# A decoder block with a gated delta rule on eight cores: another order at each head's start and in the first head

## The chip, the cores and the metric

The kernel runs on the eight cores of one Trainium2 chip. Each core has a matrix engine (TensorE, "PE" in the profile), VectorE ("DVE"), ScalarE ("ACT") and GpSimd ("POOL"), which run their own instruction lists and wait for one another at semaphores, and SyncE ("SP"), whose queue issues the DMAs. The metric is the device time in microseconds (us) of the slowest core. The profiled execution's slowest core was core 6, and every row below is of that core.

## The reference

One decoder layer over x of 1 x 1024 x 1024 in float32. One wide projection feeds a gated DeltaNet (8 heads of 128, short causal convolution over four taps, SiLU, chunked delta rule) and a stick-breaking attention (8 heads of 128). Their outputs are merged by sigmoid gates, and a gated MLP with a convolution of three taps and a final RMSNorm follow:

```python
h = rmsnorm(x, norm1_w) @ w_in
dn_qkv, dn_a, dn_b, dn_gate, sb_qkv, gate_logits = jnp.split(h, SPLIT_IDX, axis=-1)
dn_qkv = jax.nn.silu(causal_dwconv(dn_qkv, dn_conv_w))
dq, dk, dv = jnp.split(dn_qkv, 3, axis=-1)          # dq, dk: l2norm per head
beta = sigmoid(dn_b);  g = -exp(dn_A_log) * softplus(dn_a + dn_dt_bias)
# delta rule: S_t = e^g_t S + beta_t k_t (v_t - e^g_t S^T k_t)^T,  o_t = S_t^T q_t
o_dn = rmsnorm(gated_delta_rule(dq, dk, dv, g, beta), dn_norm_w) * silu(dn_gate)
# stick breaking: A[t,s] = beta[t,s] * prod_{s<j<t} (1 - beta[t,j]),  s < t
o_sb = stick_breaking_attention(sq, sk, sv)
x = x + (gA * (o_dn @ w_proj_dn) + gB * (o_sb @ w_proj_sb)) @ w_out
u = causal_dwconv(rmsnorm(x, norm2_w) @ ffn_w_up, ffn_conv_w)
x = x + (silu(gate) * up) @ ffn_w_down;  return rmsnorm(x, norm_f_w)
```

## The kernel before

**Tiling.** Each core owns 128 of the 1024 tokens. The recurrence and the attention look back over all earlier tokens, so each core works on a frame of 1024 tokens that ends with its own 128 and computes keys and values for the frame, and queries and gates for its own tokens alone. Nothing passes between cores.

**The heads' loop.** A head has four big units (`DN_K`, `DN_V`, `SB_V`, `SB_K`: a weight slice of 128 columns against the frame) and three own units (`DN_Q`, `DN_G`, `SB_Q`: against the own tokens). A big unit is two halves of 512 tokens, each of eight steps `k`, and a step is three matmuls: a float32 product is made of a high and a low part, `n_hi*w_hi + n_hi*w_lo + n_lo*w_hi` (L366). A unit's weights arrive in `w_raw`; ScalarE makes the high part (`split_hi`, L284), GpSimd the low part (`split_lo`, L290). VectorE reads a finished bank with the tokens' factors `rstd_rows` (L423) and runs the taps (L344).

The loop has 44 slots per head (`SLOTS`). In slot `t` of head `h`, each engine runs its lists of head `h` (attention, delta rule) and of head `h+1` (projection, convolution, `early`: keys' norms, decays, triangle). Head 0's projection has a loop of its own in front, where nothing but projection and `early` work runs: the first head below. The order on an engine is thus written by hand, in tables of slots: `TAP_SLOTS`, `Q_TAPS`, the SiLUs' slots, `TURN_SLOT` 31 (the keys' transposes, L493), `ROWS_SLOT` 36 (transposes that spread `rows` over a bank, L498), `Q_TURN_SLOT` 38.

**A head's delta rule.** Slot 1 spreads two columns of `rows` ("gq", L498). ScalarE makes `ck`, `kd`, `eg`, `decT` (L636), VectorE `decT` (L815) and from slot 2 the inverses of the diagonal 16x16 blocks (`vec_solve`, `join_blocks`, L787). They pass through DRAM: SyncE's queue writes the triangle (`triangle_to_rows`), reads it as rows, and at the end writes and reads the inverses (`inverse_to_columns`, `blocks_out`, `blocks_in`). Slots 12 to 17 join them by levels 4 to 6 on TensorE (P L567, X L570, Y L576), with copies by ScalarE and VectorE. Slots 18 to 41 walk the eight chunks of 128 (L587, L599; VectorE's `S`, L842). `V_TURN_SLOT` 7 holds the values' eight transposes on TensorE ("v0", "v1", L493) and ScalarE's eight scaled copies of them ("vb0", "vb1").

**SyncE's order** in a head: the weights of `DN_K`, `DN_V`, the own units (`load_own`, L310), then the triangle's DMAs of the head before, `SB_V`, the inverse's DMAs, `SB_K`. A load waits until its buffer is free.

**The first head** must first build its factors. Each of 16 pieces of x is squared, by ScalarE and GpSimd in turn, and TensorE sums the squares over partitions with a matmul by ones (`sum_squares`, L1163), spread behind the projection's steps by `between`; ScalarE takes roots, and `std_columns`, VectorE's reciprocal (L1328), `token_factors` and `factors` make the columns and rows. The small projection `AB` (decays and beta of all heads) goes behind the values' first eight steps, is read by VectorE into `ab_rows` (L1374) and turned at `AB_TURN` (23, L1213); softplus, `decays` (slot 32) and the running sums (`SUMS_SLOT` 31) follow.

**The last head.** From slot 9 of head 7 a second block of instructions, which all engines enter after the first has ended, runs the rest of that head with the merge gates' units (`gate_steps`, 128 steps at L331, each two matmuls in the trace, their weights loaded at L310 in a ring), then the merge, `w_out` and the MLP (L1542, L1554).

## Time and profile before

| | |
|---|---|
| median of the runs | 883.2 us |
| lowest, highest of the runs | 878.61, 983.95 us |
| the profiled execution | 878.53 us |
| its span on core 6, the slowest | 876.7 us |
| span of the eight cores | 869.9 to 876.7 us |
| busy PE, DVE, ACT, POOL | 822.3 (94%), 518.5 (59%), 383.0 (44%), 217.6 us (25%) |
| mean granted clock by core | 0.984 to 0.988 |
| DMA | 93.92 MB, mean 107 GB/s |

The span is from a core's first to last instruction; busy times are those of each engine's instructions. In the rows below, a window line has one stretch with the busy time and count of each engine in the order PE, PEld (weight loads), DVE, ACT, POOL. A timeline line begins with the start in us and the duration; then come engine, line of the kernel, operation, output<-inputs, shapes and the number of instructions put together. In square brackets is the idle time of that engine just before, with what ended it. "SPq" is SyncE's queue.

### The profile page before, as it was taken

To read this page: it belongs to the slowest core of one execution; us is meant where nothing else is said; L and a number is where in the kernel's file an instruction comes from. 1 tells how busy PE (TensorE), PEld (TensorE's weight loads), DVE (VectorE), ACT (ScalarE), POOL (GpSimd) and SP (SyncE) were. 2 spreads that over 40 slices of the span, in tenths; PEclk is the share of its full clock that TensorE was granted. 3 is DMA by queue.
4 is the path that set the end of the run, shared out by engine and by line. 5 is a ranking of instruction groups with operands and counts; after the bars stand their busy time and mean duration, and the time that the engine had idled before them with its cause. 6 is when DMAs were issued, how large, how long until landed. Compare 5 with 4: busy or idle time off the path is not lost. (4 is left out here: it accounts for less than half of the span.)

```text
span 876.7 us, 14176 instructions; the slowest of 8 cores (869.9 to 876.7 us)
## 1 busy us (share of the span) xinstructions
PE 822.3 (94%) x5408; PEld 697.9 (80%) x5408; DVE 518.5 (59%) x1126; ACT 383.0 (44%) x879; POOL 217.6 (25%) x182
## 2 busy tenths in 40 slices
PE   5878899999999999999999999999997999999997
PEld 3547688877887887788788778878886999999996
DVE  6343746485566648556664855666472422498886
ACT  6316533564454356446435644643562320323333
POOL 3611212131131213113121311312110100165654
PEclk9998899999999999999999999999998999999999
DMA  8400410211041021203102210411206829799993
GB/s 247 143 24 1 126 31 25 97 36 50 1 126 31 25 94 37 51 1 110 47 25 81 51 50 1 122 36 30 93 10 192 295 98 285 232 312 326 316 314 114
DMA packets 41554, 93.92 MB, mean 107 GB/s; under 512 B 21776, under 2 KB 24080, under 8 KB 35728
## 3 DMA queue, kind: packets, MB, share of 16 engines
q1 hardware_dynamic: 41488, 93.02, 34.6%
q8 instruction: 43, 0.70, 0.3%
q14 instruction: 23, 0.19, 0.1%
HBM read 91.43 MB, written 1.57 MB: 106 GB/s over the span
## 5 line engine op out<-in xcount | busy, mean ns | idle before, releaser
L366 PE MATMUL psum<-n_hi,w_hi 128*128 128x512 f32 x512 | 228.0, 445 | 18.9 <-DVE n_lo L1322 10.5
L366 PE MATMUL psum<-n_hi,w_lo 128*128 128x512 f32 x512 | 203.1, 397 | 0.0
L366 PE MATMUL psum<-n_lo,w_hi 128*128 128x512 f32 x512 | 202.9, 396 | 0.0
L290 POOL TENSOR_TENSOR w_lo<-w_raw,w_hi 128x1024 fp32r<-128x1024 f32 x31 | 75.2, 2426 | 256.0 <-ACT w_hi L284 238.6
L366 PEld LDWEIGHTS psum<-n_hi,w_hi 128*128 128x128 f32 x512 | 98.2, 192 | 38.5 <-issue 24.1
L366 PEld LDWEIGHTS psum<-n_hi,w_lo 128*128 128x128 f32 x512 | 97.4, 190 | 22.6
L366 PEld LDWEIGHTS psum<-n_lo,w_hi 128*128 128x128 f32 x512 | 98.5, 192 | 14.3 <-issue 2.6
L1542 PEld LDWEIGHTS psum<-scratch,ring 128*128 128x128 f32 x704 | 81.8, 190 | 2.0 <-issue 0.5
L1542 PE MATMUL psum<-scratch,ring 128*128 128x130 f32 x704 | 82.3, 275 | 0.3 <-DVE scratch L1688 0.3
L331 PE MATMUL psum<-n_own,wo 128*128 128x130 f32 (+1 forms) x544 | 71.1, 284 | 0.8 <-PEq L1038 0.8
L331 PEld LDWEIGHTS psum<-n_own,wo 128*128 128x128 f32 x544 | 67.4, 198 | 1.3 <-DVE nsk L423 0.9
L1692 DVE SCALAR_TENSOR_TENSOR scratch<-scratch,taps 128x128 f32<-128x128 f32 x88 | 64.1, 728 | 3.4 <-DVE scratch L1688 0.3
L636 ACT ACTIVATE vnew<-psum 128x128 f32<-128x128 f32 x64 | 18.2, 284 | 94.6 <-PE psum L587 94.5
L828 DVE COPY scratch<-psum 128x512 f32<-128x512 f32 x24 | 16.6, 692 | 69.7 <-PE psum L570 69.7
L837 DVE SCALAR_TENSOR_TENSOR rr<-psum,tab,scratch 128x128 f32<-128x128 f32 x56 | 19.5, 349 | 61.8 <-PE psum L581 61.8
L1529 POOL TENSOR_TENSOR w_lo<-ring,w_hi 128x1024 fp32r<-128x1024 f32 x15 | 36.2, 2414 | 76.1 <-ACT w_hi L1627 76.1
L636 ACT ACTIVATE R<-psum 64x256 f32<-64x256 f32 x48 | 18.2, 380 | 78.3 <-PE psum L567 78.0
L875 POOL TENSOR_TENSOR scratch<-scratch,level_mask 128x512 f32<-128x512 f32 x24 | 31.6, 1333 | 69.0 <-PE psum L567 58.7
L344 DVE SCALAR_TENSOR_TENSOR nv<-pre,cwt,nv 128x512 f32<-128x512 f32 x48 | 45.4, 945 | 1.1
L842 DVE SCALAR_TENSOR_TENSOR S<-S,tab,psum 128x128 f32<-128x128 f32 x48 | 16.5, 343 | 47.7 <-PE psum L599 47.7
L344 DVE SCALAR_TENSOR_TENSOR nk<-pre,cwt,nk 128x512 f32<-128x512 f32 x48 | 44.0, 917 | 0.4
L636 ACT ACTIVATE scratch<-psum,tab 128x128 f32<-128x128 f32 x128 | 34.7, 381 | 11.4 <-PE psum L493 11.4
(265 smaller groups left out, 1471.5 us busy)
## 6 DMA issues: line engine op xcount, KB each, us to landing
ring<-w_tail SPq DMA_DIRECT2D x45, 1024.0 KB, 7.3
wo<-w_own SPq DMA_DIRECT2D x34, 512.0 KB, 7.0
w_raw<-w_frame SPq DMA_DIRECT2D x32, 512.0 KB, 3.9
scratch<-x_t SPq DMA_DIRECT2D x16, 256.0 KB, 8.7
w_raw<-w_own SPq DMA_DIRECT2D x6, 512.0 KB, 6.6
blocks_out<-scratch SPq DMA_DIRECT2D x64, 8.0 KB, 1.5
scratch<-blocks_in SPq DMA_DIRECT2D x64, 8.0 KB, 2.0
x_own<-x_t SPq DMA_DIRECT2D x1, 520.0 KB, 13.9
```

Source lines behind the costliest of these rows:

```text
L290: pool.tensor_tensor(w_lo[U % 2][:, :, :], w_raw[U % 2][:, :, :], w_hi[U % 2][:, :, :].bitcast(F32), ALU.subtract).then_inc(lo_split, 1)
L331: mm = pe.matmul(own_bank(O, width), weights[:, k, :], act_rows[:, k, QOWN - width:QOWN], start=(k == 0), stop=(k == KB - 1))
L344: v.scalar_tensor_tensor(out=y, in0=x, scalar=w[:, DN_TAPS - 1 - j:DN_TAPS - j], in1=y, op0=ALU.mult, op1=ALU.add).then_inc(taps, 1)
L366: mm = pe.matmul(gemm_bank[half], w[U % 2][:, k, :], a[:, k, halves(half)], start=(k == 0 and j == 0), stop=(k == KB - 1 and j == 2))
L636: return act.activation(dst, src, func, **kw)
L828: v.tensor_copy(X[:, 0:T // 2], dbank[1]).then_inc(delta_vec, 1)
L837: v.scalar_tensor_tensor(out=rr[:, :], in0=dbank[1][:, chunk(0)], scalar=col(NBEG, n), in1=vb[:, chunk(n)], op0=ALU.mult, op1=ALU.add).the ...
L842: v.scalar_tensor_tensor(out=S[:, :], in0=S[:, :], scalar=col(EGLAST, n), in1=dbank[1][:, chunk(2)], op0=ALU.mult, op1=ALU.add).then_inc(d ...
L875: pool.tensor_tensor(Cs[level % 2][:, 0:T // 2].rearrange("p (n b s) -> p n b s", n=TB, b=nb), dec.rearrange("p (n b r s) -> p n b r s", n ...
L1529: pool.tensor_tensor(d_lo[f % DOWN_RING][:, :, :], landed(pool, down_unit(f)), d_hi[f % DOWN_RING][:, :, :].bitcast(F32), ALU.subtract).th ...
L1542: mm = pe.matmul(tail_bank(q)[:, 0:OWN], w[:, k, :], src[:, k, :], start=(k == 0), stop=(k == KB - 1))
L1692: v.scalar_tensor_tensor(out=cv[i], in0=upre[i][:, HALO - j:OWN - j], scalar=w[:, 2 - j:3 - j], in1=cv[i], op0=ALU.mult, op1=ALU.add).then ...
```

## The change

- **Values.** The last two taps of the values' second half go from the first slot of the next head (`SLOTS`) to its slots 5 and 6, behind the inversion on VectorE. Their SiLU goes from slot 3 to 8, with the gate's SiLU behind it (before at slot 31, with the query's). The transposes go from slot 7 to slots 13 and 15, between levels.
- **Keys' bank.** VectorE reads `SB_K`'s first half at slot 4 ahead of its solve, in front of the last join, not behind it.
- **Order on ScalarE.** The query's SiLU goes from 31 to 28, `Ln` from slot 34 to 33, the split of the unit two behind `DN_V` from 33 to 34.
- **SyncE.** The own units' loads are in front of `DN_V`'s.
- **First head.** `early` runs five slots earlier (the query's part two). The second half's eight squares are added by seven adds of VectorE and summed by one matmul. `AB` takes four parts for eight; its bank is read at slots 18 and 19 (before 18 and 23), turned at 20, and its running sums are at 25. The first factors come behind the adds, the second ones at slot 13, `n1_own` at 12 (before 12 and 16).
- **Last head.** 40 of the gate steps lie ahead of level 4 (before 14), the rest is spread to the merge.

```diff
+FIRST_EARLIER = 5
+FIRST_QUERY_EARLIER, FIRST_Q_SILU = 2, 34
-V_TURN_SLOT = 7
+V_TURN_SLOTS = (13, 15)
...
 TAP_SLOTS = {(DN_K, 0): (12, 13, 14, 15), (DN_K, 1): (16, 17, 18, 19),
-             (DN_V, 0): (30, 34, 42, 43), (DN_V, 1): (33, 43, SLOTS, SLOTS)}
-Q_TAPS = (25, 28, 30, 30)
+             (DN_V, 0): (30, 34, 42, 43), (DN_V, 1): (33, 43, SLOTS + 5, SLOTS + 6)}
...
-K_SILU, QG_SILU, V_SILU = 28, 31, 3
+K_SILU, Q_SILU, V_SILU = 28, 28, 8
+
+SPLIT_SLOTS = {DN_V: 34}
...
 def delta_steps():
-    pe = ["gq", "v0", "v1", "qk"]
-    act = ["ck", "kd0", "kd1", "eg", "eT", "vb0", "vb1"]
+    pe = ["gq", "qk"]
+    act = ["ck", "kd0", "kd1", "eg", "eT"]
...
     for level in range(FIRST_LEVEL, LEVELS):
-        pe += [f"P{level}", f"X{level}", f"Y{level}"]
-        act += [f"P{level}", f"K{level}"]
+        i = level - FIRST_LEVEL
+        pe += [f"P{level}", f"X{level}"] + [f"v{i}"] * (i < 2) + [f"Y{level}"]
+        act += [f"P{level}", f"K{level}"] + [f"vb{i}"] * (i < 2)
         dve += [f"X{level}", f"Y{level}"]
...
-SILUS = numbered(["k0", "k1", "q", "g", "v0", "v1"])
+SILUS = numbered(["k0", "k1", "q", "v0", "v1", "g"])
...
-            if t == TURN_SLOT + 3:
+            if t == TURN_SLOT + 2:
...
-            if t == V_TURN_SLOT:
-                for i in (0, 1):
-                    act.wait_ge(delta_products, step(h, D_PE, f"v{i}"))
-                    for q in range(4):
-                        n = 4 * i + q
-                        last = out(vb[:, chunk(n)], side_bank[i][:, chunk(q)], scale=col(BETA, n))
-                    last.then_inc(delta_act, 1)
...
             if part == 0:
                 act.wait_ge(delta_products, step(h, D_PE, f"P{level}"))
@@ -670,6 +675,13 @@
 
                 kept, there = to_next(Ys[(level - 1) % 2][:, 0:T // 2], level, 0, Ys[level % 2])
                 out(there, kept).then_inc(delta_act, 1)
+            for i in (0, 1):
+                if t == V_TURN_SLOTS[i]:
+                    act.wait_ge(delta_products, step(h, D_PE, f"v{i}"))
+                    for q in range(4):
+                        n = 4 * i + q
+                        last = out(vb[:, chunk(n)], side_bank[i][:, chunk(q)], scale=col(BETA, n))
+                    last.then_inc(delta_act, 1)
             n, part = chunk_at(t)
             if part == 1:
                 act.wait_ge(delta_products, step(h, D_PE, f"vn{n}"))
...
-            if t == NORM_SLOT + 1:
-                v.wait_ge(early_act, step(h, E_ACT, "lnq"))
-                with_norm(v, h, 0, logs[:, 0, 0:2], -0.5, slice(TB - 2, TB), early_vec)
...
+        def vec_query(v, h, t):
+            if t == NORM_SLOT + 1:
+                v.wait_ge(early_act, step(h, E_ACT, "lnq"))
+                with_norm(v, h, 0, logs[:, 0, 0:2], -0.5, slice(TB - 2, TB), early_vec)
...
-            SUMS_LAG, FACTORS_AFTER = 3, KB + 7
-            AB_TURN = HALF_DONE[DN_V, 0] + 2
-            SUMS_SLOT = AB_TURN + 8
+            SUMS_LAG = 3
+            AB_PARTS, AB_READ, AB_TURN, SUMS_SLOT = 4, (18, 19), 20, 25
...
                     for h in range(HEADS):
                         if h:
                             load_unit(sp, unit(h, DN_K))
-                            load_unit(sp, unit(h, DN_V))
                             for u in range(OWN_UNITS):
                                 load_own(sp, own_unit(h, u))
+                            load_unit(sp, unit(h, DN_V))
                         if h:
                             triangle_to_rows(sp, h - 1)
                         load_unit(sp, unit(h, SB_V))
@@ -1140,7 +1153,7 @@
...
-                                pool_early(pool, h + 1, t)
+                                pool_early(pool, h + 1, t if h >= 0 else t + FIRST_EARLIER)
...
+                    def sum_added():
+
+                        pe.wait_ge(x_added, KB - 1)
+                        pe.matmul(dbank[1], ones[:, :], squares(0), start=True, stop=True).then_inc(x_ss, 1)
+
...
-                    SUMS_AFTER = {i: [i - SUMS_LAG] for i in range(SUMS_LAG, 2 * KB + SUMS_LAG)}
...
-                        for n in SUMS_AFTER.get(j, []):
-                            sum_squares(n // KB, n % KB)
-                        for half in (0, 1):
-                            if j == KB * (half + 1) + SUMS_LAG + 2:
-                                std_columns(half)
-                            if j == KB * (half + 1) + SUMS_LAG + 4:
-                                token_factors(half)
-                        if u != DN_V or i >= KB:
+                        if 0 <= j - SUMS_LAG < KB:
+                            sum_squares(0, j - SUMS_LAG)
+                        if j == 2 * KB:
+                            sum_added()
+                        if j == KB + SUMS_LAG + 1:
+                            std_columns(0)
+                        if j == KB + SUMS_LAG + 3:
+                            token_factors(0)
+                        if u != DN_V or i >= AB_PARTS:
                             return
                         if i == 0:
                             pe.wait_ge(tab_dve, TAB_DVE["wlow"])
-                        for piece in (2 * i, 2 * i + 1):
+                        for piece in range(2 * KB // AB_PARTS * i, 2 * KB // AB_PARTS * (i + 1)):
...
@@ -1200,6 +1218,10 @@
                                            start=False, stop=(k == KB - 1))
                             if k == KB - 1:
                                 mm.then_inc(ab_sum, 1)
+                        if i == 0:
+                            std_columns(1)
+                        if i == 1:
+                            token_factors(1)
...
-                        pe_early(pe, 0, t)
+                        pe_early(pe, 0, t + FIRST_EARLIER)
+                        pe_query(pe, 0, t + FIRST_QUERY_EARLIER)
...
-                        act.wait_ge(x_ss, KB * half + KB)
+                        act.wait_ge(x_ss, KB + half)
...
                     for t in range(SLOTS):
-                        act_silus(act, 0, t)
+                        act_key_silus(act, 0, t + FIRST_EARLIER)
+                        act_query_silu(act, 0, t)
                         for U in splits_at(0, t):
                             split_hi(act, U)
                         if t == AB_TURN + 1:
                             softplus()
                         if t == SUMS_SLOT + 1:
                             decays()
-                        act_early(act, 0, t)
+                        act_early(act, 0, t + FIRST_EARLIER)
+                        act_query(act, 0, t + FIRST_QUERY_EARLIER)
...
                             if h < HEADS - 1:
-                                act_silus(act, h + 1, t)
+                                act_key_silus(act, h + 1, t)
+                                act_query_silu(act, h + 1, t)
                                 act_early(act, h + 1, t)
+                                act_query(act, h + 1, t)
...
+                    def add_squares(k):
+                        v.wait_ge(x_sq_pool if k % 2 else x_sq_act, KB // 2 + k // 2 + 1)
+                        if k == 1:
+                            v.wait_ge(x_sq_act, KB // 2 + 1)
+                        else:
+                            v.wait_ge(x_added, k - 1)
+                        v.tensor_tensor(squares(0), squares(0), squares(k), ALU.add).then_inc(x_added, 1)
+
                     for i in range(2 * KB):
                         low_part(i // KB, i % KB)
-                        if i == FACTORS_AFTER:
-                            factors(0)
+                        if KB + 2 <= i:
+                            add_squares(i - KB - 1)
+                    add_squares(KB - 1)
+                    factors(0)
...
                         for half in (0, 1):
-                            if t == AB_TURN - 5 + 5 * half:
+                            if t == AB_READ[half]:
                                 v.wait_ge(ab_sum, half + 1)
+                                if half:
+                                    v.wait_ge(n_own, 1)
                                 v.tensor_tensor(ab_rows[:, halves(half)], side_bank[half][0:2 * AB, :],
                                                 rstd_rows[0:2 * AB, halves(half)], ALU.mult).then_inc(ab_read, 1)
                         vec_project(v, 0, t)
                         vec_convolve(v, 0, t)
+                        if t == HALF_DONE[DN_K, 0] + 2:
+                            factors(1)
                         if t == HALF_DONE[DN_K, 0] + 1:
-                            factors(1)
-                        if t == HALF_DONE[DN_K, 1] + 1:
                             v.tensor_tensor(n1_own[:, :, :], scratch[:, :, T - QOWN:T],
                                             n1w.unsqueeze(2).to_broadcast([P, KB, QOWN]), ALU.mult).then_inc(n_own, 1)
...
-                        if t == ROWS_SLOT:
+                        if t == ROWS_SLOT - FIRST_EARLIER:
                             v.wait_ge(masks, 31)
-                        vec_early(v, 0, t)
+                        vec_early(v, 0, t + FIRST_EARLIER)
+                        vec_query(v, 0, t + FIRST_QUERY_EARLIER)
...
                         for t in range(first_slots(h)):
+                            if t == HALF_DONE[SB_K, 0] + 1:
+                                vec_project(v, h + 1, t)
                             if t != NORM_SLOT + 1:
                                 vec_convolve(v, h, t + SLOTS)
                                 vec_solve(v, h, t)
@@ -1400,10 +1443,12 @@
                                 vec_attn(v, h, t)
                             if h < HEADS - 1:
                                 vec_early(v, h + 1, t)
+                                vec_query(v, h + 1, t)
                                 vec_convolve(v, h + 1, t)
                             if t == NORM_SLOT + 1:
                                 vec_delta(v, h, t)
-                            vec_project(v, h + 1, t)
+                            if t != HALF_DONE[SB_K, 0] + 1:
+                                vec_project(v, h + 1, t)
...
+            STEPS_AHEAD = 5 * KB
 
             def gate_steps(t):
 
-                steps, slots = GATES * KB, MERGE_SLOT - LAST_SLOTS
-                first, last = (max(0, min(steps, steps * (u - LAST_SLOTS) // slots)) for u in (t, t + 1))
+                steps, ahead, slots = GATES * KB, LEVEL_SLOT - LAST_SLOTS, MERGE_SLOT - LEVEL_SLOT
+
+                def made(u):
+                    if u <= LEVEL_SLOT:
+                        return max(0, STEPS_AHEAD * (u - LAST_SLOTS) // ahead)
+                    return min(steps, STEPS_AHEAD + (steps - STEPS_AHEAD) * (u - LEVEL_SLOT) // slots)
+
+                first, last = made(t), made(t + 1)
```

## Rows read from the trace of the kernel before

**Rows 1.** Stretches: length, busy us (x count) per engine, PEclk, DMA share, GB/s.

```profile
65.00:104.00 39.00, 31.61 (x168) 27.63 (x169) 19.34 (x48) 22.92 (x54) 7.88 (x7) 0.88 0.21 62
192.00:268.60 76.60, 74.94 (x478) 62.06 (x478) 47.99 (x105) 38.19 (x94) 17.52 (x12) 1.00 0.17 52
```

**Rows 2.** Waits of TensorE, whole span: us in total, times, longest.

```profile
PE psum L498 <- DVE rows L747: 12.1, 9, 3.8
PE psum L567 <- DMA scratch<-blocks_in: 7.7, 4, 6.3
...
PE psum L366 <- DVE nsk L423: 4.6, 6, 0.8
```

**Rows 3.** Timeline of TensorE, first head (columns told above).

```profile
39.03 0.47 PE L366 MATMUL psum<-n_hi,w_hi 128*128 128x512 f32 x1 [2.57 <-DVE pre L423]
...
64.92 1.06 PE L1213 MATMUL psum<-identf,scratch 32*128 32x32 f32 x8 [4.77 <-DVE scratch L1374]
...
77.60 1.04 PE L493 MATMUL psum<-identf,nk 128*128 128x128 f32 x8
...
87.70 1.86 PE L498 MATMUL psum<-identf,rows 128*128 128x128 f32 x8 [3.54 <-DVE rows L747]
...
103.83 0.43 PE L498 MATMUL psum<-identf,rows 128*128 128x128 f32 x2 [3.85 <-DVE rows L747]
```

**Rows 4.** Timeline of VectorE and GpSimd, first head.

```profile
52.70 0.18 DVE L1328 RECIPROCAL ck<-psum 128x4 f32<-128x4 f32 x1 [13.82 <-PE psum L1163]
...
99.25 3.50 DVE L344 SCALAR_TENSOR_TENSOR nv<-pre,cwt,nv 128x512 f32<-128x512 f32 x2
99.84 2.37 POOL L290 TENSOR_TENSOR w_lo<-w_raw,w_hi 128x1024 fp32r<-128x1024 f32 x1 [12.22 <-ACT w_hi L284]
```

**Rows 5.** Timeline of VectorE, ScalarE and TensorE at a head's start.

```profile
337.19 2.63 DVE L344 SCALAR_TENSOR_TENSOR nv<-pre,cwt,nv 128x512 f32<-128x512 f32 x2
...
338.60 0.32 ACT L636 ACTIVATE eg<-psum 128x130 f32<-128x130 f32 x1
...
339.74 0.47 DVE L815 SCALAR_TENSOR_TENSOR decT<-psum,rows,neg_mask 128x2 f32<-128x2 f32 x2
...
343.07 1.09 PE L493 MATMUL psum<-identf,nv 128*128 128x128 f32 x8 [0.21 <-ACT nv L390]
...
345.95 1.27 DVE L423 TENSOR_TENSOR nsk<-psum,rstd_rows 128x512 f32<-128x512 f32 x2
...
354.11 0.69 PE L567 MATMUL psum<-scratch 128*64 128x64 f32 x16 [0.70 <-DMA scratch<-blocks_in]
```

**Rows 6.** Timeline of all engines, slots 31 to 36 of a head.

```profile
312.47 1.04 PE L493 MATMUL psum<-identf,nk 128*128 128x128 f32 x8
...
316.53 1.11 ACT L284 ACTIVATE w_hi<-w_raw 128x1024 fp32r<-128x1024 f32 x1
...
317.71 2.38 POOL L290 TENSOR_TENSOR w_lo<-w_raw,w_hi 128x1024 fp32r<-128x1024 f32 x1 [0.49 <-ACT w_hi L284]
317.82 1.28 ACT L615 ACT_TABLE_LOAD   x1
...
318.61 0.35 DVE L842 SCALAR_TENSOR_TENSOR S<-S,tab,psum 128x128 f32<-128x128 f32 x1 [0.95 <-PE psum L599]
319.45 0.75 DVE L747 SCALAR_TENSOR_TENSOR rows<-logs,tab 128x8 f32<-128x8 f32 x2 [0.49 <-ACT logs L615]
...
320.17 1.09 PE L498 MATMUL psum<-identf,rows 128*128 128x128 f32 x8 [0.67 <-DVE rows L747]
```

**Rows 7.** Timeline of VectorE, TensorE, SyncE's queue, last head; landing of L310.

```profile
651.80 1.37 DVE L423 TENSOR_TENSOR nsk<-psum,rstd_rows 128x512 f32<-128x512 f32 x2
...
655.49 2.40 PE L331 MATMUL psum<-n_own,wo 128*128 128x130 f32 x20
...
662.33 0.43 SPq L310 DMA_DIRECT2D wo<-w_own  x1
DMA to landing us min/median/max: 6.2/6.2/6.2
```

More of the change, by code:

```diff
@@ L318, in splits_at @@
                 U = unit(head_of(h, u), u) + 2
-                if t == HALF_DONE[u, 1] + 1 and U < BIG_UNITS * HEADS:
+                if t == SPLIT_SLOTS.get(u, HALF_DONE[u, 1] + 1) and U < BIG_UNITS * HEADS:
                     made.append(U)
@@ L527, in pe_early, with pe_query @@
                     mm.then_inc(early_products, 1)
+        def pe_query(pe, h, t):
             if t == Q_TURN_SLOT:
+                pe.wait_ge(silus, step(h, SILUS, "q"))
+                if h:
+                    pe.wait_ge(delta_vec, step(h - 1, D_DVE, "at"))
                 for q in (0, 1):
@@ L550, in pe_delta @@
                 mm.then_inc(delta_products, 1)
+            for i in (0, 1):
+                if t == V_TURN_SLOTS[i]:
+                    pe.wait_ge(silus, step(h, SILUS, "v1"))
+                    pe.wait_ge(delta_act, step(h, D_ACT, f"kd{i}"))
+                    turn(i, side_bank[i], nv, delta_products)
             level, part = level_at(t)
@@ L672, in act_delta @@
                 out(there, kept).then_inc(delta_act, 1)
+            for i in (0, 1):
+                if t == V_TURN_SLOTS[i]:
+                    act.wait_ge(delta_products, step(h, D_PE, f"v{i}"))
[3 more added lines that the diff above has]
+                    last.then_inc(delta_act, 1)
             n, part = chunk_at(t)
```

24 lines of the change are left out of this document (10 added, 14 removed).

## The prediction

> **What bounds the kernel now.** The profiled execution took 878.5 us for a span of 876.7; the runs shown have a median of 883.2 and a lowest of 878.6, so it stands at the lowest and 0.5% under the median. I read the table of stretches first: in a steady head the matmul queue is busy 74.94 of 76.60 us, between 65 and 104 us, in the first head, 31.61 of 39 at a mean granted clock of 0.88 [rows 1]. So TensorE sets the pace, and time can only come from its waits or its instructions. Its waits [rows 2]: 12.1 us for `rows` from VectorE (seven of 0.7, two long ones in the first head), 7.7 for the inverse blocks by DMA (6.3 of it in the last head), and six of 0.8 for the keys' bank. The timeline of the first head shows where the rest goes [rows 3]: TensorE passes the values' first step at 39.03, the small table's transposes at 64.92 after 4.77 idle, the keys' transposes at 77.60, `rows` at 87.70 after 3.54 idle, and head 0's slot 1 at 103.83 after 3.85 idle.
>
> **First head.** Before, VectorE stood 13.82 us until 52.70 for the second half's roots [rows 4], since eight sums of squares and their transposes were spread behind the values' steps; the keys' taps and `n1_own` queued behind it, and TensorE met them at 64.92. After, seven adds on VectorE (about 0.7 each, five of them in its waits for ScalarE) and one sum replace eight sums, so the roots come with the values' first step. Walking the new order with the durations of the trace:
> - The first factor now waits for the last two adds (+1.4 on VectorE), but is no longer behind the sums: the values start at 36.9 for 39.03.
> - Eight steps (0.69 each), 32 small-table matmuls (0.23 each), one sum (0.9), two sets of transposes (1.4) and one half-clock spell (1.7 lost) take 16.7. VectorE has `ab_rows` read by 51.5, so the transposes of slot 20 go at 52.9 with no wait, 12 us ahead of 64.92.
> - Softplus is ready at 57.2. Three own units (1.8 each) and one step follow: the keys' transposes stand at 61.2 for 77.60, but five value steps (3.5) that lay ahead of them now lie behind.
> - ScalarE then has decays and beta (two table loads, 3.4), eight squares (2.2), a table load and Ln (1.6), in that order: `rows` at 67.1 for 87.70. TensorE waits 1.5 there. The added order costs this much; without it the wait would be nil.
> - 23 steps, `rows`, keys' products (1.8) and, with some spell of half clock, reach slot 1 of head 0 at 83. Its `rows` no longer wait: VectorE makes them at slot 41, ahead of the values' taps and of GpSimd's split that had held it to 103.78 (the second tap of [rows 4], then `rows`, in one queue).
> That is 103.83 - 83 = 21 us. Bounds: 16 (another wait and another spell) to 25 (no spell).
>
> **Start of each head (heads 1 to 6).** Rows of the head that starts near 334 stand for all [rows 5]. Two taps of 2.63 together held `decT` at 339.74, while ScalarE's `eg` was done at 338.92: moving them lets the solve start 0.8 earlier. The keys' bank read is 0.6 of the pair at 345.95 and now lies in front of the last join: it takes 0.6 back. The inverse therefore leaves 0.2 earlier, no more. SyncE is in the same place: own loads moved in front of the values' load wait for units used long before, so the triangle's DMAs find the queue empty as before (cost nothing; if own units were late the triangle would be). TensorE, however, gets to level 4 sooner: its 0.8 wait for the keys' bank goes, and the values' transposes (eight, 0.85 net of overlap, 343.07) lie behind level 4 now. At 354.11 it already waited 0.70. Over the six heads level 4 began 0.3 late on average; after, it begins 0.2 earlier than the DMAs allowed, with 1.7 of waiting on average, and then does the 0.85 of transposes. So -0.2 + 0.85 = +0.66 a head, six times: +4.0. Bounds: if the blocks landed 0.7 sooner, 0; if they land 0.5 later, +7. The copies that follow the transposes (eight, 2.2) run on ScalarE between two levels where it waits for TensorE; should they hold a level, 0.5 a head more. The values' SiLU and the gate's lie at slot 8 in front of a split that is needed 10 us later: nothing.
>
> **The rows at slot 36 (seven times).** The split of the keys' unit goes from slot 33 to 34 and Ln from 34 to 33. Now: transposes at 312.47, squares, split at 316.53, Ln at 319.11, and VectorE's two small `rows` instructions from 319.45 [rows 6]. The first of them, 0.15 alone, ended with GpSimd's subtraction (317.71 + 2.38 = 320.09), and TensorE's `rows` went at 320.17. The same is seen at 100.10: a tap with both inputs in SBUF, begun 0.26 behind GpSimd's 99.84, ended after it [rows 4]. After: no q and g SiLU ahead of the squares, so squares 313.55, Ln 317.0, `vnew`, split 317.5, GpSimd from 318.65 to 321.0. VectorE can't issue `rows` before it has updated S at 318.61 (+0.27 = 318.88). So it comes 0.2 behind GpSimd and is held to 321.0: TensorE's `rows` at 321.1 for 320.17, +0.94, seven times: +6.6. Bounds: if VectorE came first, TensorE would not wait at all, -0.84 a head, -5.9. I take the first, since ScalarE's order leaves GpSimd 0.2 ahead. The Trainium skill bears on this (GPSIMD Engine Reference, Specifications): GpSimd shares its SBUF interfaces with VectorE, and contention is with VectorE instructions in a 2-port mode or with two SBUF inputs. The trace agrees, in the 0.67 that a 0.15 instruction took; without such sharing this term would be -5.9.
>
> **Last head.** Its first nine slots end at a change of block that all engines must reach. VectorE was last, with the banks' reads 651.80 to 653.17 [rows 7]. After, its solve (0.6 later by the read in front) is followed by two taps (1.5), and ScalarE's last SiLU pair closes the block about 1.8 later, with the inverse's DMA behind it. TensorE fills the wait: 40 gate steps instead of 14 stand ahead of level 4, at 0.22 to 0.24 each (a step is two matmuls of the trace, 20 of them took 2.40), so 5.8 less remains after it; the transposes add 0.85, and 40 steps plus the sv transposes last until the blocks land or 1 to 3 longer. Level 4 goes 1.8 to 3.9 later: net -3.2 to -1.0. But the sixth gate unit is loaded behind the inverse's DMAs: issued at 662.33 and 6.2 to land, it will be wanted 2 after level 4 and land 4.4 or more after it: 2.3 to 3.7 of waiting. Sum +1, bounds -3 and +5.
>
> **Sum.** -21 + 4.0 + 6.6 + 1 = -9.4, so 869.
>
> **Rivals.**
> - VectorE wins the race at slot 36. For it: the margin is 0.2 us, from sums of four intervals. Against: the same order in all seven heads. Then -21 + 4 - 5.9 + 1 = -22: **857**.
> - First head gives less: the long order on ScalarE (decays before squares) meets a wait that I place too early, and spells of half clock stay. For it: TensorE still waits at two places by my walk. Then -14 + 11.6: **876**.
> - Slower: the longer wait at level 4 drops the clock. Waits of 3.5 and more in the first head were followed by spells at the lower clock (mean 0.88 [rows 1]), the 0.7 of 354.11 was not; 1.7 lies between, and at level 4 it comes back in every head. Each spell would cost 1.7 to 3.4. It decides from 1.6 a head: with 2.5 a head, 869 + 15 = **884**. The Trainium skill has this as a rule (TensorE: Matmul & The Clock Gate, HAM oscillation): an array that waits for a DMA in every tile falls back to the lower clock each time. The first head agrees.
> - The taps' move does nothing for the solve (something else holds `decT`, as GpSimd's masks): +0.8 a head, **874**.
>
> **How the numbers follow.** Forecast 0.52, the race won 0.22, less in the first head 0.13, spells 0.08, the idle move 0.05. The range 856 to 880 leaves out the worst of the spells and the best first head. The measurement tells about 2% from no change, so 861 and 896 are the bounds: faster by more takes the won race and a few of the forecast's best cases, 0.26; slower 0.04; within 0.70.
>
> **What would show it.** Right: level 4's matmuls wait about 1.7 for the inverse blocks in each head; the keys' bank no longer appears among TensorE's waits; head 0's slot 1 near 83; `rows` at slot 36 waited for 1.8, and VectorE's small instruction lasting until GpSimd's subtraction ends; the last head's gate steps in a block of 40 and a wait for w_own after level 4. Wrong: `rows` at slot 36 without a wait (857), any spell of half clock between 110 and 640 (884), or slot 1 later than 88.

## The result, and the profile after

The changed kernel took 883.6 us (median of 20 runs) for 879.4 before (20 runs): a ratio of 1.0051 with a 95% interval of 1.0033 to 1.007. Runs in which four of the cores, one die, had a lower clock and took some per cent longer count in the medians and ranges, but not in this ratio or those below. That is 0.5% slower, inside the bounds of 861 and 896 that the prediction counts as no change, where 869 had been forecast with a range of 856 to 880. The profiled execution took 884.2 us, its span on the slowest core 882.4. The view of the cores (span, mean granted clock) is the first surprise:

```profile
core 0: 882.4 us, clock 0.974
core 1: 872.3 us, clock 0.983
core 2: 865.1 us, clock 0.989
```

Before, the cores lay within 7 us at clocks of 0.984 to 0.988. Now they lie within 17, and the slower a core, the lower its clock, nearly without exception. Core 2 is 4.8 us faster than any core before. So the work did get shorter, and something that differs from core to core gave it back. All rows of "after" below are of core 0 unless core 2 is named.

**The first head came out close to the forecast.** Timeline of TensorE, the answers to [rows 3]:

```profile
36.13 0.76 PE L372 MATMUL psum<-n_hi,w_hi 128*128 128x512 f32 x1 [1.87 <-DVE pre L431]
...
53.10 0.68 PE L1235 MATMUL psum<-identf,scratch 32*128 32x32 f32 x8
...
61.73 1.04 PE L501 MATMUL psum<-identf,nk 128*128 128x128 f32 x8
...
67.02 1.09 PE L506 MATMUL psum<-identf,rows 128*128 128x128 f32 x8 [0.81 <-DVE rows L759]
...
83.04 0.38 PE L506 MATMUL psum<-identf,rows 128*128 128x128 f32 x2
```

The five marks had been put at 36.9, 52.9, 61.2, 67.1 and 83. The long waits before them are gone: 20.8 us gained at slot 1. At head 0's level 4, 18.9 of them are left on the mean core: TensorE waits 2.4 to 3.1 us there for the inverse blocks, where it waited for nothing before.

**The heads gave it back.** TensorE's waits over the span (total, times, longest), the answers to [rows 2]:

```profile
PE psum L577 <- DMA scratch<-blocks_in: 20.2, 7, 4.5
PE psum L506 <- DVE rows L759: 11.0, 8, 1.5
...
PE psum L337 <- DMA wo<-w_own: 3.7, 1, 3.7
PE psum L337 <- PEq L1051: 3.1, 1, 3.1
```

The wait for the keys' bank (4.6 before) has left the list. The wait for the inverse blocks at level 4 has grown from 7.7 in four, 6.3 of it in one, to 20.2 in seven. The timeline shows it in three heads in a row of core 0 (the first two lines end with their view, so that their duration and count are cut short):

```profile
183.38 0.91 PE L577 MATMUL psum<-scratch 128*64 128x64 f32 x12 [3.47 <-DMA scratch<-blocks_in]
...
266.30 1.01 PE L577 MATMUL psum<-scratch 128*64 128x64 f32 x14 [4.50 <-DMA scratch<-blocks_in]
...
346.89 0.69 PE L577 MATMUL psum<-scratch 128*64 128x64 f32 x16 [2.62 <-DMA scratch<-blocks_in]
```

and in a quiet head of core 2:

```profile
339.38 0.69 PE L577 MATMUL psum<-scratch 128*64 128x64 f32 x16 [1.92 <-DMA scratch<-blocks_in]
```

The stretches of core 0 (columns as in [rows 1]) show what stands behind the two longest waits, and a whole head without a spell:

```profile
181.90:189.00 7.10, 5.62 (x32) 4.85 (x33) 1.95 (x3) 1.39 (x4) 1.16 (x1) 0.52 0.32 72
264.00:271.00 7.00, 4.70 (x28) 3.93 (x29) 1.94 (x3) 1.39 (x3) 1.16 (x1) 0.51 0.22 76
346.90:424.70 77.80, 74.46 (x476) 61.95 (x476) 46.31 (x104) 38.21 (x92) 17.03 (x12) 1.00 0.19 50
```

A granted clock of 0.52 and 0.51 is the lower of the two levels, 1.2 GHz, in about all of the stretch. A **spell**, below, is a stretch at that level. Before, no core had one between 110 and 600 us; after, the eight cores have 26 in that part. Eight more, one a core, begin between 101.5 and 104.1 us at head 0's level 4; before, that spell lay ahead of it. Spells after 600 us, where every kernel has some, the one before too, are not in the counts.

For the tables below I take the start of each head's level 4 (the first matmul of L577, L567 before, L576 in some kernels) from the timeline of each of the eight cores. "Six heads" is the mean time from head 0's level 4 to head 6's, "quiet head" the shortest single one, "rest" the mean from head 6's level 4 to the end.

| | level 4 of head 0 | six heads | quiet head | spells 110 to 600 us | rest |
|---|---|---|---|---|---|
| before | 121.2 | 461.2 | 76.5 | 0 | 290.7 |
| after | 102.3 | 476.7 | 77.7 | 26 | 295.1 |

So: -18.9 in the first head, +15.5 in six heads, +4.4 in the rest, 0.9 longer on the mean core; the slowest, with the most time in spells, is 5.7 longer.

The wait and the clock can be told apart in the same timelines. I take from each of the 48 heads of "after" the wait at its end, in front of the next level 4:

| head of "after" | heads | us without that wait |
|---|---|---|
| no spell | 20 | 75.9 to 76.0 |
| one spell about half as long as the two above | 22 | 77.3 to 77.6 |
| one spell as long as those | 6 | 77.9 to 78.7 |

So a spell costs 1.3 to 2.8 us beside the wait that it follows. On the mean core the six heads hold 15.0 us of waiting at level 4 (1.8 before) and 6.0 us lost by spells (none before), and all else in them is 3.8 us shorter, which adds up to the +15.5.

**Rows at slot 36** (core 2), the answer to [rows 6]:

```profile
304.13 2.36 POOL L296 TENSOR_TENSOR w_lo<-w_raw,w_hi 128x1024 fp32r<-128x1024 f32 x1 [2.26 <-ACT w_hi L290]
304.21 0.35 DVE L856 SCALAR_TENSOR_TENSOR S<-S,tab,psum 128x128 f32<-128x128 f32 x1 [0.96 <-PE psum L609]
304.48 2.11 DVE L759 SCALAR_TENSOR_TENSOR rows<-logs,tab 128x8 f32<-128x8 f32 x2
...
306.56 1.09 PE L506 MATMUL psum<-identf,rows 128*128 128x128 f32 x8 [1.46 <-DVE rows L759]
```

GpSimd's subtraction ends at 306.49, and VectorE's two 8-column instructions, begun at 304.48, last 2.11 us. TensorE waits 1.46 for the 0.67 of [rows 6]. The place, the holder and the size (+0.94 forecast, +0.79 here) are those of the prediction.

**Last head.** TensorE, then SyncE's queue:

```profile
658.71 4.79 PE L337 MATMUL psum<-n_own,wo 128*128 128x130 f32 x26 [3.12 <-PEq L1051]
...
670.34 0.69 PE L577 MATMUL psum<-scratch 128*64 128x64 f32 x16
...
675.29 1.67 PE L337 MATMUL psum<-n_own,wo 128*128 128x130 f32 x6 [3.67 <-DMA wo<-w_own]
...
666.54 0.91 SPq L316 DMA_DIRECT2D wo<-w_own  x2
```

The 40 steps cover the wait for the blocks (level 4 waits for nothing), TensorE stands 3.12 us at the change of block (0.76 before), and then 3.67 for `w_own`, which was forecast at 2.3 to 3.7.

### The profile page after: what moved, and what is told of

Same layout as the page of the kernel before. It is cut to its first block and busy times, and to the rows that moved or that the text cites. A ratio compares the mean times of both kernels' runs of the same rounds, so it can differ in the third digit from the quotient of the medians.

```text
span 882.4 us, 14179 instructions; the slowest of 8 cores (865.1 to 882.4 us)
## 1 busy us (share of the span) xinstructions
PE 821.3 (93%) x5394; PEld 701.1 (79%) x5394; DVE 514.5 (58%) x1133; ACT 384.0 (44%) x880; POOL 216.7 (25%) x182
## 5 line engine op out<-in xcount | busy, mean ns | idle before, releaser
L889 POOL TENSOR_TENSOR scratch<-scratch,level_mask 128x512 f32<-128x512 f32 x24 | 28.9, 1219 | 61.9 <-PE psum L577 51.6
L1002 POOL TENSOR_TENSOR scratch<-scratch 128x511 f32<-128x511 f32 (+1 forms) x16 | 19.5, 1221 | 83.3 <-DVE scratch L982 59.2
```

The costliest lines, as they stand in the source:

```text
L889: pool.tensor_tensor(Cs[level % 2][:, 0:T // 2].rearrange("p (n b s) -> p n b s", n=TB, b=nb), dec.rearrange("p (n b r s) -> p n b r s", n ...
L1002: pool.tensor_tensor(b[:, first:last], b[:, first:last], k[:, first + 1:last + 1], ALU.mult).then_inc(attn_pool, 1)
```

## The experiments

Sixteen kernels, in four sets of four (e1 to e4, e5 to e8, e9 to e12, e13 to e16); the kernels of a set ran on one chip, and the sets on three chips. In the first set all kernels, that before too (899.2), ran their last 100 to 180 us mostly at a granted clock of 0.81, and in the second and third some executions did; there the six heads in the middle are compared, which that doesn't touch, and the ratio is given with that reserve. Most kernels are the changed one with parts put back.

**e1: the first head alone.**

```diff
-V_TURN_SLOTS = (13, 15)
+V_TURN_SLOTS = (7, 7)
...
-             (DN_V, 0): (30, 34, 42, 43), (DN_V, 1): (33, 43, SLOTS + 5, SLOTS + 6)}
+             (DN_V, 0): (30, 34, 42, 43), (DN_V, 1): (33, 43, SLOTS, SLOTS)}
...
-K_SILU, Q_SILU, V_SILU = 28, 28, 8
+K_SILU, Q_SILU, V_SILU = 28, 31, 3
...
-                            if t == HALF_DONE[SB_K, 0] + 1:
-                                vec_project(v, h + 1, t)
```

(with it, in heads 1 to 7, `Q_TAPS`, Ln, the split and the gate's SiLU, SyncE's order and the 14 gate steps as before)

> The changed kernel with the heads and the last head put back (values' taps, SiLU and transposes, keys' bank, ScalarE's order, SyncE's order, 14 gate steps); only the first head's new order stays. Theory: the first head's gain is real and stands alone, since level 4 of head 0 begins 18 to 20 us earlier in the changed kernel (102.4 for 121.3 on core 0): 879.4 - 19 = 860 us, periods of 76.5 to 77.3 us between the heads' levels 4 as before, no half clock between 110 and 640 us. Rival: an earlier first head only makes something wait later (weights that are not there, inverse blocks): 868 or more, with longer periods in heads 1 to 3.

Measured: ratio 0.9803 (0.9787 to 0.982), six heads in 461.1 us, the shortest 76.5, no spell. Level 4 of head 0 at 102.4. The first head's gain stands alone and costs the heads nothing; the median was 882.0 us, with the last part at 0.81, for 860 expected.

**e2: e1 and the values' move.** (taps, SiLU and transposes as in the change)

> As e1_first_only, and the values' taps, SiLU and transposes moved as in the change. Theory (waits sized by work taken from in front of level 4): 1.0 us of transposes less in front of level 4, VectorE's read of the keys' bank still makes TensorE wait 0.8: level 4 waits about 1.2 us for the inverse blocks, under the 2.0 at which the half clock was seen, so +0.4 to +0.9 us in each of six heads and no spell: 863 to 866 us. Rival (the move itself brings the spells): waits over 2 us and half clock in most heads, 870 or more.

Measured: six heads in 462.3, the shortest 76.6, no spell; ratio 0.9874 (0.9843 to 0.9905). Better than I thought, for a reason I had missed. TensorE's longest lists of waits on core 2:

```profile
PE psum L372 <- DVE nsk L431: 12.3, 7, 4.5
...
PE psum L577 <- DMA scratch<-blocks_in: 4.5, 4, 2.2
```

The solve, and the bank's read behind it, come 0.8 us earlier than in e1, and what else the transposes left empty is waited for the keys' bank (1.3 us a head for 0.8 in e1; the 4.5 is in the last head), not for the blocks. Behind that read TensorE has 7.3 us of work to level 4, as long as the inverse's trip takes. The read paced TensorE in step with the transfer. The move is not free at the end: the rest from head 6's level 4 is 313.7 us for 311.5 in e1.

**e3: the change with the transposes in front of level 4.**

```diff
-V_TURN_SLOTS = (13, 15)
+V_TURN_SLOTS = (11, 11)
```

> The changed kernel with the values' eight transposes (and ScalarE's copies of them) at slot 11, in front of level 4, in place of slots 13 and 15. Clock theory: the wait at level 4 falls from 1.8 to 4.5 us to 0.9 to 3.5, the work behind it falls by 0.85 a head, and most of the spells of half clock between 170 and 600 us go: six times 0.85, and two to four spells at about 2 us each on the slowest core: 870 to 874 us. Rival (the clock costs nothing of its own, only the waits do): -5 us, 878.

Measured: six heads in 463.2 us (476.7 in the change), the median wait at level 4 of heads 1 to 6 is 1.05 us (2.19 in the change), one spell on eight cores where the change had 26. The change itself has 473.3 to 476.7 us in six heads in three executions (after, e5, e14; none of them beside e3 and e4), so e3 saves 10 us or more, for 0.85 six times, 5.1, of work brought in front of the wait. Ratio 0.9844 (0.9827 to 0.986), with a last part at 0.81. Its quiet head is 76.8 us for 77.7, which is 5.4 us in six heads. What is left goes with the spells and with shorter waits for late blocks.

**e4: the change with useless work in the wait.**

```diff
-                    for q in range(4):
+                    for q in (0, 1, 2, 3) * (3 if h < HEADS - 1 else 1):
                         tr = pe.transpose(z_pair[i][:, chunk(q)], nsv[:, chunk(4 * i + q)], identf[:, :])
```

> The changed kernel with the eight transposes of the attention's values, at slot 10 of heads 0 to 6, done three times over: 16 transposes, 2.0 us of useless work on TensorE in the place of its wait at level 4; the results are the same. Clock theory: level 4 begins when the inverse blocks land, as before, but TensorE isn't idle there, so the half clock between 170 and 600 us goes where the wait falls under 2 us, and the kernel becomes faster by two to four spells at about 2 us: 875 to 879 us although it does more. Rival (waits alone cost): the same time, 883 to 884, or more by the part of 2.0 us that doesn't fit in a wait of 1.8.

TensorE on core 2 (24 transposes for 8), and its middle part (columns as in [rows 1]), on core 0:

```profile
329.47 2.78 PE L907 MATMUL psum<-identf,nsv 128*128 128x128 f32 x24
335.41 0.69 PE L577 MATMUL psum<-scratch 128*64 128x64 f32 x16 [0.41 <-DMA scratch<-blocks_in]
```

```profile
110.00:600.00 490.00, 479.28 (x3105) 400.21 (x3105) 292.47 (x649) 239.43 (x573) 106.96 (x75) 1.00 0.18 50
```

No spell on any core between 110 and 600 us, and six heads in 469.4 us for the change's 473.3 to 476.7: 16 transposes a head more, and 4 to 7 us faster. The quiet head stays at 77.7, as the waits' share of the theory wants. The kernel's own time, 893.9 (ratio 0.9945, 0.9929 to 0.9962), holds the last part at 0.81. This is the cleanest sign of the clock's part: nothing was taken away but idle time. It rests on one profiled execution against three of other sets; e1 and e16, one kernel in two sets, differ by 0.9 us in six heads.

**e5 and e14: the change again**, without an edit, once for each of two chips.

> The changed kernel itself once more, beside the kernels of this set, so that the parts can be compared with the whole on one chip. Theory (spells of half clock behind waits of 2 us and more at level 4): ratio to the kernel before 1.00 to 1.01 and spells between 170 and 600 us on most cores, where the first-head-only kernel of e1 had none. Rival (the cost of the heads is work and waits alone): the same ratio on every core, no more than 10 us above e1.

Measured for e5: 20 spells, six heads in 473.3, quiet head 77.7. Its times lay from 879.8 to 968.1 and the kernel before's from 895.0 to 914.8, so its ratio, 0.9726 (0.9602 to 0.985), says little: the heads repeat, the ratio doesn't.

**e6: e1 and the keys' bank in front of the last join.** (`vec_project` at slot 4 ahead of the solve)

> As e1_first_only, and only VectorE's read of the keys' bank moved in front of the last join. Theory (TensorE was bound by that read: 7.3 us of its work stand between it and level 4, and the inverse's transfer takes 6.9 to 7.3 us): TensorE's 0.8 wait for the bank goes, the inverse leaves 0.5 later, so level 4 waits 1 to 1.5 us for the blocks and each head becomes 0.4 us longer: ratio 0.983, +2.5 us on e1. Rival: the read in front frees TensorE and the heads get shorter by up to 0.8 us each, ratio 0.975.

Measured: six heads in 462.8, the shortest 76.8, the median 76.9, median wait at level 4 1.34, three spells; ratio 0.9617 (0.9534 to 0.97), to runs of before from 895.0 to 914.8 us. +0.3 to +0.4 a quiet head, as expected; the heads did not get shorter, and the rival falls.

**e7: e1 and ScalarE's order.** (`Q_TAPS`, the SiLUs' slots, Ln at 33, the split at 34)

> As e1_first_only, and only ScalarE's order of the change (the query's SiLU at slot 28, the gate's at 3, Ln at 33, the split of the values' unit at 34). Theory (VectorE's small rows instruction is held until GpSimd's subtraction ends): TensorE's wait for rows grows from 0.7 to 1.4 us in seven heads: +5 us on e1, ratio 0.986. Rival (the earlier Ln lets rows pass in front of GpSimd in this company): no wait for rows, -4 us, ratio 0.976.

Measured: six heads in 466.0, the shortest 77.3, no spell, `rows` waited for 11.0 us in eight (5.4 in e6). +0.8 a head. Its five runs lay from 869.0 to 968.2, so that its median (943.9) says nothing; the profiled heads do.

**e8: e7 with the split late.**

```diff
-SPLIT_SLOTS = {DN_V: 34}
+SPLIT_SLOTS = {DN_V: 37}
```

> As e7_first_scalar, but the split of that unit's weights at slot 37 for 34 in the heads, so that GpSimd's subtraction begins behind the rows. Theory: VectorE's rows instructions take 0.3 us, TensorE waits 0 to 0.3 for them for 0.7 in e1: -3 to -5 us on e1, ratio 0.975. Rival: the later split makes the projection wait for its weights, or holds another VectorE instruction: no gain on e1.

Measured: a miss of another kind. The wait for `rows` went (0.8 us in all on core 7), and the shortest head fell to 75.9, but the median head rose to 78.2, and 25 spells came; ratio 0.9619 (0.952 to 0.9717), with the same reserve as e6's. Waits of TensorE on core 7, and the triangle's eight DMAs there, from the view of DMA issues (count, KB each, us to landing):

```profile
PE psum L371 <- DVE nsk L430: 23.9, 7, 5.6
```

```profile
blocks_out<-scratch SPq DMA_DIRECT2D x8, 8.0 KB, 5.7
```

and in e7, the same core and stretch of the run:

```profile
blocks_out<-scratch SPq DMA_DIRECT2D x8, 8.0 KB, 1.6
```

The late split frees its buffer late, so SyncE issues a weight load and three own loads right in front of the triangle's small DMAs, which land after 5.7 us for 1.6; in the six heads and on all cores it is 4.5 to 5.7 for 1.5 to 1.6. The solve then starts late, and TensorE waits up to 5.6 for the bank behind it.

**e9: e1 and the 40 gate steps.**

> As e1_first_only, and only the last head's gate steps of the change: 40 ahead of level 4 for 14. Theory (the sixth gate unit's weights are loaded behind the inverse's DMAs and come 6 us after them): level 4 of head 7 begins no earlier, TensorE waits 1.5 to 4 us for w_own behind it, and 5.8 us of steps less remain: -2 to -4 us on e1. Rival (the 40 steps last longer than the blocks take, and level 4 is late by the rest): level 4 begins 4 us later and the sum is +0 to +2 us on e1.

Measured: rest 291.1 us on the mean core (290.8 in e16, the same kernel without the steps): no gain, no loss. Level 4 of head 7 waits for nothing and comes 79.4 us after head 6's (77.0 to 78.7 in e1), and the sum is even. The rival had the sum, though its level 4 is 1.5 us later on the mean core and not 4. Ratio 0.9623 (0.9594 to 0.9652), to runs of before from 891.0 to 911.2 us.

**e10, e11 and e12: fill and cover**, on e6.

```diff
-PARTS_IN_SLOT = [2, 2, 2, 2, 2, 2, 2, 2, 2, 2, 2, 2,
+PARTS_IN_SLOT = [2, 2, 2, 2, 2, 2, 2, 2, 2, 2, 2, 3,
                  2, 2, 2, 2, 2, 2,
-                 1, 1, 1, 1, 1, 1, 1, 1, 1, 1, 1, 1, 1, 1, 1, 2, 2, 1, 2, 1, 2, 1, 2, 1, 2, 0]
+                 1, 1, 1, 1, 1, 1, 1, 1, 1, 1, 1, 1, 1, 1, 1, 1, 2, 1, 2, 1, 2, 1, 2, 1, 2, 0]
...
+                                if t != ROWS_SLOT:
                                     pe_early(pe, h + 1, t)
                                 pe_query(pe, h + 1, t)
                             pe_project(pe, h + 1, t, n1_hi, n1_lo)
+                            if t == ROWS_SLOT:
+                                pe_early(pe, h + 1, t)
```

The table's part is e10, the transposes' part e11, both are e12.

> As e6_first_keys, and one of the projection's steps that stood at slot 33 done at slot 11, in front of level 4 (table 3 at slot 11 and 1 at slot 33, for 2 and 2). Theory (level 4 of e6 waits 1.2 to 1.4 us for the blocks, and TensorE's other work fills the rest of a head): the wait falls to 0.5 to 0.7 and each head gets shorter by about 0.6 us: heads of 76.3 us for 76.9, -4 us on e6. Rival (the step fills a wait but is missed in slot 33, where another wait opens): heads of 76.9 us as in e6.

> As e6_first_keys, and in the heads TensorE's transposes of rows at slot 36 stand behind that slot's two projection steps, not in front of them. Theory (TensorE's 0.7 wait for rows is for an instruction that comes when it comes; two steps, 1.4 us, cover it): no wait for rows, heads of 76.2 us for 76.9, -4 us on e6. Rival (what reads those transposes, VectorE's decays and ScalarE's exponentials, is late by the same 0.7 to 1.4 and TensorE waits there): heads of 76.9 us.

> e10_parts_ahead and e11_rows_behind together. If the two waits are independent: heads of 75.6 us, -8 us on e6, and about 30 us under the changed kernel's slow cores; if the head is bound by the chain from ScalarE's SiLU to the inverse instead: no shorter than the better of the two.

| | six heads | quiet head | median wait at level 4 | spells |
|---|---|---|---|---|
| e6 | 462.8 | 76.8 | 1.34 | 3 |
| e10 | 463.9 | 77.0 | 0.63 | 0 |
| e11 | 458.1 | 75.9 | 1.35 | 5 |
| e12 | 457.2 | 75.9 | 0.62 | 0 |

e10's step left the wait at level 4, but its heads got no shorter: its wait for `rows` is 0.88 us where e6's was 0.66, and where the rest of the 0.7 went isn't shown. e11 gained what it should (0.9 a head): its rows transposes wait for nothing. e12 is no shorter than e11 in a quiet head, but its waits are under 1.2 and it has no spell. Their ratios are 0.9615 (0.942 to 0.981) for e11 and 0.9612 (0.9524 to 0.97) for e12; e10 had none, its runs lay from 863.6 to 934.0.

**e13: values and keys together, without ScalarE's order and the 40 steps.**

> The first head's new order, the values' move, the keys' bank in front of the last join and SyncE's order; ScalarE's order and the last head's steps as before the change. Theory: TensorE gives up 1.0 us of transposes and 0.8 of waiting in front of level 4, so level 4 waits 1.8 to 2.0 us in quiet heads and more where the blocks land late, and half clock follows in one to four heads of most cores; quiet heads are 77.0 us (76.5 + 0.1 + 0.4, as e2 and e6 have it). Rival (the spells come from the later rows of ScalarE's order): no spells here between 110 and 600 us.

Timeline of TensorE, core 2:

```profile
261.62 1.12 PE L577 MATMUL psum<-scratch 128*64 128x64 f32 x16 [3.02 <-DMA scratch<-blocks_in]
...
499.94 0.69 PE L577 MATMUL psum<-scratch 128*64 128x64 f32 x16 [2.48 <-DMA scratch<-blocks_in]
...
661.40 1.12 PE L577 MATMUL psum<-scratch 128*64 128x64 f32 x16 [4.88 <-DMA scratch<-blocks_in]
```

Measured: 876.6 us, 33 spells, the most of all, the median wait 2.42 us, the shortest head 76.8. The two moves that cost the heads next to nothing (e2) and 0.3 (e6) by themselves make the spells together. SyncE's order, which e2 and e6 don't have, is in e13 too, so its share in this is not shown.

> The changed kernel beside e16 on one chip. Theory: quiet heads of 77.8 us for 76.5 in e16, a spell costs 1.5 to 3 us a piece, the last head 2 to 5 us: 12 to 20 us above e16 on the slowest core. Rival: only the quiet heads' 1.3 us six times and the last head, 8 to 11 us above.

> The first head's new order alone (the kernel of e1), beside e14 and e15 on one chip. Theory: 18 to 20 us under the kernel before where the last 100 us of both are at full clock, heads of 76.5 us, no half clock between 110 and 600 us.

**e15: e16 with the rows' transposes behind the projection** (the second half of the diff of e11).

> As e16_first_again, and TensorE's transposes of rows at slot 36 behind that slot's two projection steps; the keys' bank is read where it was before. Theory: TensorE's 0.7 wait for rows goes and level 4 waits 0 to 0.8 us, so heads are 75.8 us and no spell comes between 110 and 600 us: 5 us under e16. Rival (without the wait for rows TensorE meets the keys' bank or level 4 that much earlier and waits there): 76.5 us as in e16.

These four on one chip, whose last part was at full clock in their profiled executions:

| | median us | ratio to before (interval) | six heads | spells | rest |
|---|---|---|---|---|---|
| e16, first head alone | 859.4 | 0.9772 (0.9727 to 0.9817) | 460.2 | 0 | 290.8 |
| e13, values and keys too | 876.6 | 0.9968 (0.9937 to 0.9998) | 473.7 | 33 | 293.9 |
| e14, the whole change | 881.8 | 1.0022 (0.9989 to 1.0055) | 475.3 | 21 | 294.5 |
| e15, e16 and rows behind | 853.6 | 0.9725 (0.9656 to 0.9794) | 455.4 | 0 | 290.6 |

Runs of the kernel before lay from 876.9 to 913.6 here, so between these four the medians say more than the ratios. In e15 level 4 waits for nothing in a quiet head of core 2, and neither do the rows' transposes:

```profile
299.96 1.03 PE L505 MATMUL psum<-identf,rows 128*128 128x128 f32 x8
...
331.69 0.69 PE L576 MATMUL psum<-scratch 128*64 128x64 f32 x16
```

e14 is 22.5 us over e16, 21.3 between the slowest profiled cores (878.6 and 857.3), more than the 12 to 20 expected. e15 beats both kernels: 28 us under the change and 5.8 under the first head alone, from one moved call.

## Why the prediction was wrong, point by point

**The first head: the size right, its sums loose.** Slot 1 of head 0 at 83.04 for 83; gain 20.8 for 21, of which 18.9 reach level 4. By itself it is worth 2.0 to 2.3% against before (e1, e16), 17 to 20 us. That 83 was met so closely is in part luck. The items to the small table's transposes add up to 16.9 and not 16.7, which from 36.9 gives 53.8 and not 52.9 (measured 17.0, from 36.13 to 53.10). And 23 steps, `rows` and the keys' products from 67.1 would end near 86; the trace has 19 steps there.

**The heads' start: smaller than forecast, and made up otherwise.** Forecast +0.66 a quiet head; measured +0.1 for the values (e2), +0.3 to 0.4 for the keys' bank (e6), and +0.4 for both (e13 against e16). What I had missed is e2's: the solve starts 0.8 earlier, and the rest of the transposes' time is waited for the bank, so the move is even.

**Rows: right.** +0.94 forecast, +0.8 a head (e7), by the mechanism named: VectorE held until GpSimd's subtraction ends. The wait itself is 1.46 us, where the prediction's last paragraph has 1.8. The rival in which VectorE wins (0.22) fell. Quiet heads are 77.7 us for 76.5, +1.2, where 0.66 + 0.94 = +1.6 was forecast.

**The step that failed is the price of the wait at level 4.** I put it at 1.7 us on average and at no clock. Quiet heads have that wait (1.8), but the mean was 2.5, the median 2.2, and it reached 4.5. Timeline and landings of cores 0 and 2 give the reason: the inverse's blocks land 6.9 to 9.6 us after SyncE issues its first transfer, and TensorE, which before was ready 7.35 us after that issue, is now ready after 5.33. The same lateness was there before (7.0 to 8.4) and mostly hidden. Idle then costs more than itself. In six heads +15.5 us were measured, of which the quiet heads' +1.2 make 7.2, and 8.3 lie in late blocks and spells; the spells' own part is 6.0. A head of the change with a spell lasted 79 us and more for the quiet 77.7. In e4, with 2.0 us of useless work in the wait, 4 to 7 us of the six heads come back. The rival "the longer wait drops the clock" had the right place, the right mechanism and 884 us, and I gave it 0.08, because the 0.7 of [rows 5] had no spell and 1.7 lay between that and 3.5. The trace before narrows this: its wait of 2.57 us at 39.03 [rows 3] has a spell begin within 1.4 us of its end (granted clock 0.50 from 40.1 to 43.4 us), on every core alike, while waits up to 1.38 us had none. 1.7 lay between 1.4 and 2.6, and the wait was sure to be longer wherever the blocks came late, so 0.08 was too little; I would now say a third.

Taken over the sixteen experiments and the two kernels, TensorE's idle times between 110 and 620 us with a spell beside them (begun within 2 us of their end at the latest) were none of 1,466 from 0.3 to 1.5 us, 38 of 130 from 1.5 to 2, 52 of 83 from 2 to 3, and 44 of 49 above.

The Trainium skill (TensorE: Matmul & The Clock Gate, HAM oscillation) tells of a kernel whose every tile waited for a DMA and started cold. The trace agrees in kind, with 26 spells at a clock of about 0.5 behind the waits for `blocks_in`; here shorter idle times than the 3 to 5 us of its example were enough, as 90 of the counts above show.

**The last head: mis-sized.** Forecast +1 (-3 to +5). The rest is +4.4 on the mean core; e14 has +3.7 against e16. The 40 steps are worth +0.3 (e9). Another +3.1 are in e13, which has none of them (+2.2 of it in e2, by the values' move alone): taps, SiLU and the keys' read in front of the change of block, where TensorE stood 2.90 us for 0.76 (2.9 in e2 too). I had that delay at 1.8 and counted it as covered by the steps.

**The bounds.** The upper end, 880, took in the extra wait and hardly a spell. The time is that of the slowest of eight cores, and each meets its own late blocks: on core 2, with two spells in six heads, the span was 865.1, within the range; on core 0, with four, three of them the long kind, 882.4.

Not settled: why the blocks land late in heads 1 and 2 above all (3.0 to 4.5 us of waiting in head 2, with and without a spell). In head 2 it is already the first of the inverse's transfers that is late: it lands after 3.0 to 3.6 us, for 1.9 to 2.0 in all other heads. The order of SyncE's loads was only tried together with other parts, in e3 and e13, and has no number of its own.

## What to carry to other kernels

A short wait of the matrix engine that keeps step with the true bound can be worth keeping: taken away, the same time is waited in one longer piece, and here 134 of 262 pieces of 1.5 us and more brought the lower level of the clock with them, at 1.3 to 2.8 us a time. Before a wait is shifted, write down each idle piece of TensorE that results, with its late cases on the worst core, and fill the long ones with work from behind them. Test the parts of a bundle by themselves and in pairs: here one part held all of the gain, and two that were nearly free in the heads alone took most of it back together (with SyncE's order beside them).

## What the runs showed of the hardware

- Useless matrix work can make a kernel's heads shorter: 2.0 us more of it a head, 4 to 7 us less in six heads (e4 against after, e5 and e14, none of them of its set).
- A head with a spell lasted 1.3 to 2.8 us longer than one without, the wait at its end taken off (after; 1.3 to 2.9 in e5 and e14).
- A VectorE instruction with both inputs in SBUF, 0.15 us long otherwise, took 2.0 us when it began behind GpSimd's running subtraction (after, slot 36). The Trainium skill (GPSIMD Engine Reference, Specifications) names two SBUF inputs as a case of contention; the trace agrees, and shows the holding to last to the end of GpSimd's instruction.
- Eight DMAs of 8 KB took 5.7 us to land behind 2 MB of weight loads in the same queue, for 1.6 without (e8).
